# The down linear of the first feed-forward as seven block products

### What is the reference?

```python
def _conv_ffn(h, w_up, conv_w, conv_b, w_down):          # first block
    gate, up = jnp.split(h @ w_up, 2, axis=-1)           # 2 x 2816 features
    gate = _dwconv(gate, conv_w, conv_b)
    return (jax.nn.silu(gate) * up) @ w_down             # (512 x 2816) @ (2816 x 1024)
...
x = x + mod_l[5] * _conv_ffn(h2, ...)
...
return _rmsnorm(x, final_norm_g)
...
h = rms_norm(x, norm_mix_pre[l])                         # second block
proj = h @ w_in[l]                                       # q and k first ("qk2")
```

### What does the change do?

The 2816 x 1024 weight is taken as two by two blocks (11 x 128 inputs by 512 outputs each), and the activations as two halves of features by two halves of tokens. Seven products of such blocks replace the eight. Each product is 11 x 4 weight blocks of 128 x 128 with 256 tokens moving. Five of the seven weights are sums or differences of blocks: GpSimd now makes these `down1_sums` in HBM, 16 of 24 tile sums during the mixer, the rest and the difference during the up linear; the sums for the second feed-forward are made later, from qk2 on. The inputs of products 0 and 1 are split during the up linear, where VectorE also makes the differences that the other products take; those are split two products ahead, during the down linear. Products are added to x, with the gate or its negative, as each ends; product 2 is accumulated onto product 0 in PSUM. The last three tiles of the last product are done block by block. Weight tiles of the down linear go to seven or eight places instead of three, and seven tiles of qk2 too. The squares for the final norm of the first block are made during qk2, those of the next norm during the last two products.

```diff
-    for o in range(KC):
-        l.block("down", "w_ffn_down", o)
+    l.products("down", "w_down1", "down1_sums")
...
+        DOWN_TARGETS = [((FIRST, (0,), -1),), ((SECOND, (0,), 1), (FIRST, (1,), 1)), ((SECOND, (0,), 1),), ((FIRST, BOTH, 1),),
+                        ((SECOND, BOTH, 1),), ((SECOND, (1,), -1), (FIRST, (1,), 1)), ((FIRST, (1,), 1),)]
+        DOWN_BANKS = [(0, 1), (2, 3), (0, 1), (4, 5), (2, 3), (0, 1), (2, 3, 4, 5)]
...
-                linear(W["down"] + 3 * o, 3, b, a_hi, a_lo, (s_a_hi, s_a_lo) if o == 0 else None)
...
+            def down_product(p, j, i):
+                (hi, lo), w = kept_at(W["down"] + PER_PRODUCT * p + j // 2)[0], slice(j % 2 * T + i * P, j % 2 * T + (i + 1) * P)
...
+                opens = j == 0 and columns == HALVES[0] and p != 2
+                dst, high_of, low_of = bank[b][:, columns], a1_hi[:, j, p % 2, :], a1_lo[:, j, p % 2, :]
+                e.matmul(dst, hi[:, w], high_of, start=opens, stop=False, skip_group_check=True)
+                e.matmul(dst, lo[:, w], high_of, start=False, stop=False, skip_group_check=True)
+                return e.matmul(dst, hi[:, w], low_of, start=False, stop=j == HC - 1, skip_group_check=True)
...
+            for n in range(PRODUCTS * PER_PRODUCT - BY_BLOCK):
+                p, part = divmod(n, PER_PRODUCT)
+                e.wait_ge(s_lo, W["down"] + n + 1)
+                for j in range(2 * part, min(2 * part + 2, HC)):
+                    down_inputs(p, j)
+                    for i in range(KC // 2):
+                        done = down_product(p, j, i)
@@ in vector_program
+            for n in range(PRODUCTS * PER_PRODUCT - BY_BLOCK):
+                p, i = divmod(n, PER_PRODUCT)
+                low(kept_beyond(n))
+                if i == PER_PRODUCT - 1:
+                    for at in range(len(DOWN_TARGETS[p])):
+                        add_products(p, at)
+                if p + 2 < PRODUCTS:
+                    down_low(p + 2, i)
@@ in gpsimd_program
+            def sum_of_quarters(n):
+                p, i = list(SUMMED)[n // PER_PRODUCT], n % PER_PRODUCT
+                one, other = SUMMED[p]
+                part = slice(i * SLOT, min((i + 1) * SLOT, HC * T))
+                moved(e.dma_start(down1_sums[SUM_AT[p], :, part], io["w_down1"][one, :, part]))
+                e.wait_ge(*s_w1_moved.at(16 * moves))
+                moved(e.dma_start(down1_sums[SUM_AT[p], :, part], io["w_down1"][other, :, part], accum_op=ALU.add))
```

More of the change, by code:

```diff
@@ L84 @@
 DOWN2_KEPT = KEPT + RESIDENT
+NEXT_KEPT = 5
+BY_BLOCK = 3
 PRODUCTS = 7
@@ L109, in __init__, with products @@
         self.io, self.load, self.tile_load, self.where, self.first, self.n_rows = io, [], [], [], {}, EARLY_ROWS
+    def products(self, group, weights, sums):
+        for p in range(PRODUCTS):
+            w = self.io[weights][PLAIN[p], :, :] if p in PLAIN else self.io[sums][SUM_AT[p], :, :]
+            for i in range(PER_PRODUCT):
+                first, beyond = i * SLOT, min((i + 1) * SLOT, HC * T)
+                self.tile(group, w[:, first:beyond], beyond - first, 2 * i, (beyond - first) // T)
     def row(self):
@@ L177, in load_order @@
         l.block("up2", "w_up2", FC + f)
[L178 to L182, removed]
+    l.products("down2", "w_down2", "down2_sums")
     return l
@@ L430, in two_blocks, with down_places, kept_beyond @@
         low, high = slice(0, P // 2), slice(P // 2, P)
-        down2_sums = nc.dram_tensor("down2_sums", (1 + len(SUMMED), P, HC * T), F32, kind="Internal").ap()
-        loads = load_order({**io, "down2_sums": down2_sums})
+        down1_sums, down2_sums = (nc.dram_tensor(f"down{n}_sums", (1 + len(SUMMED), P, HC * T), F32, kind="Internal").ap() for n in (1, 2))
+        loads = load_order({**io, "down1_sums": down1_sums, "down2_sums": down2_sums})
         W = loads.first
         N_TILES = len(loads.tile_load)
+        def down_places():
+            last_at = {("kept", t % KEPT): t for t in range(W["down"] - KEPT, W["down"])}
+            last_at.update({("input", n): W["down"] - 1 for n in range(RESIDENT)})
+            last_at.update({("next", n): H_FREE for n in range(NEXT_KEPT)})
+            placed = {}
+            for t in range(W["down"], W["qk2"] + 7):
+                kinds = ("kept", "input" if t < H_FREE else "next")
+                places = [("kept", t % KEPT)] if t >= W["qk2"] + 4 else [place for place in last_at if place[0] in kinds]
+                place = min(places, key=lambda of: last_at[of])
+                placed[t], last_at[place] = (place, last_at[place]), t
+            return placed
+        H_FREE = W["down"] + 5 * PER_PRODUCT
+        DOWN_PLACES = down_places()
+        def kept_beyond(n):
+            t = W["down"]
+            while t in DOWN_PLACES and DOWN_PLACES[t][1] <= W["down"] + n:
+                t += 1
+            return t
         def kept_at(t):
             u, n, m = t - W["up"], t - W["out2"], t - W["down2"]
+            if t in DOWN_PLACES:
+                (kind, at), last = DOWN_PLACES[t]
+                if kind == "kept":
+                    return (w_hi[:, at, :], w_lo[:, at, :]), last
+                if kind == "next":
+                    return (next_hi[:, at, :], next_lo[:, at, :]), last
+                return tuple(h[:, 2 * at:2 * at + 2, :].rearrange("p k n -> p (k n)") for h in (h_hi, h_lo)), last
             if u in (0, 1, 6):
@@ L668, in split_count, with added_products, x1_count, down_place @@
             return j + 1 if p < 2 else HC + PER_PRODUCT * (p - 2) + j // 2 + 1
+        DOWN_TURN = (UP_TURN + 2 * FC) % 6
+        QK2_TURN = DOWN_TURN
+        FIRST, SECOND, BOTH = range(KC // 2), range(KC // 2, KC), (0, 1)
+        DOWN_TARGETS = [((FIRST, (0,), -1),), ((SECOND, (0,), 1), (FIRST, (1,), 1)), ((SECOND, (0,), 1),), ((FIRST, BOTH, 1),),
+                        ((SECOND, BOTH, 1),), ((SECOND, (1,), -1), (FIRST, (1,), 1)), ((FIRST, (1,), 1),)]
+        DOWN_BANKS = [(0, 1), (2, 3), (0, 1), (4, 5), (2, 3), (0, 1), (2, 3, 4, 5)]
+        SQUARE_ORDER = ([*FIRST, *SECOND], [*SECOND, *FIRST])
+        def added_products(p):
+            return sum(len(blocks) for targets in DOWN_TARGETS[:p] for blocks, _, _ in targets)
+        def x1_count(half, o):
+            n = 0
+            for p, targets in enumerate(DOWN_TARGETS):
+                for at, (blocks, halves, _) in enumerate(targets):
+                    if half in halves and o in blocks:
+                        n = added_products(p) + at * len(blocks) + blocks.index(o) + 1
+            return n
+        def down_place(p, i):
+            per = KC // 2 // len(DOWN_BANKS[p])
+            return (DOWN_TURN + DOWN_BANKS[p][i // per]) % 6, HALVES[i % per]
+        def act1_count(f):
+            return f + 1 if f < HC else HC + 5 * (f - HC) + 1
+        def a1_part(p, j, count):
+            first, second = slice(j, j + count), slice(HC + j, HC + j + count)
+            early, late = HALVES
+            return {2: a1[:, first, early], 3: a1[:, second, early], 4: a1[:, first, late], 5: apart[:, first, :], 6: a1[:, second, late]}[p]
         def pairs_of_down2(turn):
@@ L1152, in tensor_program, with down_inputs @@
                     linear(W["up"] + o, 1, b, h_hi, h_lo)
[L1153 to L1156, removed]
-                linear(W["down"] + 3 * o, 3, b, a_hi, a_lo, (s_a_hi, s_a_lo) if o == 0 else None)
[L1158 to L1177, removed]
+                freed[b] = (s_up_act, act1_count(o // 2)) if o % 2 else (s_up_conv, o // 2 + 1)
+            turn = DOWN_TURN
+            def down_product(p, j, i):
+                (hi, lo), w = kept_at(W["down"] + PER_PRODUCT * p + j // 2)[0], slice(j % 2 * T + i * P, j % 2 * T + (i + 1) * P)
+                b, columns = down_place(p, i)
+                if j == 0 and columns == HALVES[0]:
+                    free(b)
+                opens = j == 0 and columns == HALVES[0] and p != 2
[3 more added lines that the diff above has]
+                return e.matmul(dst, hi[:, w], low_of, start=False, stop=j == HC - 1, skip_group_check=True)
+            def down_inputs(p, j):
+                e.wait_ge(s_a_hi, split_count(p, j))
+                e.wait_ge(s_a_lo, split_count(p, j))
             def third_sum(half):
@@ L1189, in third_spread @@
                 freed[b] = h_three.plain.at(KC * (half + 1))
[L1191 to L1194, removed]
+            for n in range(PRODUCTS * PER_PRODUCT - BY_BLOCK):
[5 more added lines that the diff above has]
+                        done = down_product(p, j, i)
+                        if j == HC - 1 and i < KC // 2 - 1:
+                            done.then_inc(s_down_block.sem, 1)
+                done.then_inc(s_used, 1)
+                if part == PER_PRODUCT - 1:
+                    for i in (0, 2):
+                        freed[down_place(p, i)[0]] = (s_x1f, added_products(p + 1))
+                if n == 33:
                     third_sum(0)
-                elif k == 6:
+                elif n == 35:
```

(178 more changed lines are left out.)

152 lines of the change are left out of this document (79 added, 73 removed).

### What does the profiler show before the change?

The page is one execution under the profiler, slowest core; times in us unless marked ns, Lnnn a source line. Parts: engine busy times, 40 slices in busy tenths (PEclk is TensorE's granted clock), DMA queues, the critical chain, the costliest instruction groups (busy, mean ns, idle before and its releaser), DMA issues.

```text
span 1341.6 us, 17461 instructions
## 1 busy us (share of the span) xinstructions
PE 1327.0 (99%) x6892; PEld 1104.7 (82%) x6892; DVE 826.3 (62%) x1171; ACT 628.6 (47%) x911; POOL 54.7 (4%) x73
## 2 busy tenths in 40 slices
PE   9999999999999999999999999999999999999998
PEld 6787877898888888889888778788898888888886
DVE  5679875785554443235535554444877856666897
ACT  6646768553333333223434555333734333434764
POOL 0000000000001111111000000000000500000000
PEclk9999999999999999999999999999999999999999
DMA  9834412423367676776232111233504625323763
GB/s 375 313 125 150 148 50 85 151 80 141 141 193 194 181 190 174 202 186 168 82 112 76 67 63 67 71 100 120 189 17 176 256 94 142 110 99 114 227 205 132
DMA packets 55152, 193.46 MB, mean 144 GB/s; under 512 B 6368, under 2 KB 8672, under 8 KB 53664
## 3 DMA queue, kind: packets, MB, share of 16 engines
q1 hardware_dynamic: 46448, 156.04, 34.0%
q0 software_dynamic: 8624, 36.31, 10.7%
HBM read 184.46 MB, written 28.05 MB: 158 GB/s over the span
## 4 chain that ended last, share of the span: by engine, by line
PE 93%; DVE 4%; ACT 1%; issue 1%; DMA 0%; SPq 0%; DVEq 0%; ACTq 0%
PE banks L693 25%; PE banks L697 25%; PE banks L694 25%; PE banks L1450 3%; PE banks L1449 3%; PE banks L1448 3%; PE banks L1014 1%; PE banks L857 1%; PE banks L997 1%; PE banks L868 1%; PE banks L860 1%; PE banks L1269 1%; PE banks L1305 1%; DVE w_lo L2092 1%; PE banks L985 1%
## 5 line engine op out<-in xcount | busy, mean ns | idle before, releaser
L693 PE MATMUL banks<-h_hi,w_hi 128*128 128x512 f32 (+1 forms) x1208 | 457.4, 380 | 0.2 <-issue 0.2
L694 PE MATMUL banks<-h_hi,w_lo 128*128 128x512 f32 (+1 forms) x1208 | 453.4, 377 | 0.0
L697 PE MATMUL banks<-h_lo,w_hi 128*128 128x512 f32 (+1 forms) x1208 | 448.9, 377 | 0.2 <-DVE h_lo L2559 0.2
L2092 DVE TENSOR_TENSOR w_lo<-raw_w,w_hi 128x1024 fp32r<-128x1024 f32 (+2 forms) x212 | 248.8, 1179 | 231.0 <-ACT w_hi L1486 230.8
L1486 ACT ACTIVATE w_hi<-raw_w 128x1024 fp32r<-128x1024 f32 (+2 forms) x212 | 211.4, 1003 | 188.5 <-PE banks L697 161.5
L693 PEld LDWEIGHTS banks<-h_hi,w_hi 128*128 128x128 f32 x1208 | 227.3, 188 | 46.3 <-issue 5.6
L694 PEld LDWEIGHTS banks<-h_hi,w_lo 128*128 128x128 f32 x1208 | 227.4, 188 | 40.3
L697 PEld LDWEIGHTS banks<-h_lo,w_hi 128*128 128x128 f32 x1208 | 224.4, 188 | 42.6 <-DVE h_lo L2559 0.5
L693 PE MATMUL banks<-a_hi,w_hi 128*128 128x512 f32 (+1 forms) x198 | 72.5, 366 | 0.0
L694 PE MATMUL banks<-a_hi,w_lo 128*128 128x512 f32 (+1 forms) x198 | 72.4, 365 | 0.0
L697 PE MATMUL banks<-a_lo,w_hi 128*128 128x512 f32 (+1 forms) x198 | 72.3, 365 | 0.0
(11 more groups left out here) (361 smaller groups left out, 1994.3 us busy)
## 6 DMA issues: line engine op xcount, KB each, us to landing
raw_w<-in_w_ffn_up SPq DMA_DIRECT2D x44, 512.0 KB, 4.3
raw_w<-in_w_up SPq DMA_DIRECT2D x44, 512.0 KB, 4.1
down_sums<-in_w_down POOLq DMA_DIRECT2D x40, 512.0 KB, 5.2
raw_w<-down_sums SPq DMA_DIRECT2D x25, 512.0 KB, 4.2
raw_w<-in_ada_rows SPq DMA_DIRECT2D x24, 512.0 KB, 3.8
early<-in_ada_turned SPq DMA_DIRECT2D x8, 1024.0 KB, 17.5
raw_w<-in_w_gates SPq DMA_DIRECT2D x16, 512.0 KB, 3.2
raw_w<-in_w_ffn_down SPq DMA_DIRECT2D x16, 448.0 KB, 4.2
```

Source lines behind the costliest of these rows:

```text
L693: e.matmul(dst, lhs_hi, rhs_hi, start=first, stop=False)
L694: e.matmul(dst, lhs_lo, rhs_hi, start=False, stop=False)
L697: return e.matmul(dst, lhs_hi, rhs_lo, start=False, stop=last)
L2092: e.tensor_tensor(lo[:, 0:n], raw[:, i % RAW, 0:n], hi[:, 0:n].bitcast(F32), ALU.subtract).then_inc(s_lo, 1)
```

### How fast was the old version?

| | before |
|---|---|
| time, median of 3 runs (lowest to highest) | 1343.61 us (1343.04 to 1344.24) |
| profiled execution, its span | 1342.94 us, 1341.6 us |
| TensorE busy | 1327.0 us (99%), 6892 matmuls |
| weight loads, beside the matmuls | 1104.7 us (82%) |
| VectorE busy | 826.3 us (62%) |
| ScalarE busy | 628.6 us (47%) |
| GpSimd busy | 54.7 us (4%) |
| chain that ended last | TensorE 93%, VectorE 4%, ScalarE 1%, issue 1% |
| moved by DMA | 193.46 MB, mean 144 GB/s |

### What happened to the run time?

Run time went up by 1.3%.

The changed kernel takes 1360.03 us (median of 4 runs, 1359.31 to 1362.08) against 1343.39 us for the kernel before (median of 4 runs beside it): a ratio of 1.0127, 95% interval 1.0114 to 1.0139. It is 1.3% slower.

A forecast was written before the change was run, and what follows sets the result against it. TensorE was taken to bound the kernel at the down linear: 120.5 us become 110.9, a gain of 9.6, less 1 us for waits, giving a forecast of 1334.8 us, range 1332.5 to 1339.5.

The forecast's parts named there:

- The saving on TensorE: Down linear: 924 matmuls of 256 columns take 110.9 us instead of 120.5 us, a gain of 9.6 us.
- VectorE's amount of work: Down linear: splits, low parts, additions to x and the normalization's part keep VectorE busy some 95 of 111 us.
- its 18 us for low parts of activations: Down linear, VectorE: making the low parts of five products' activations takes about 18 us, estimated at the same rate per column.
- the way to a slower kernel: Down linear: VectorE filled beyond 111 us, TensorE waits 12 us for w_lo, kernel ends at 1346 us; chance of slower 0.05.
- the 1 us taken off for waits at the ends of products and at the normalization: Down linear and handover to the next normalization: waits there take 1 us off the 9.6 us gain.
- the DMA share of whole slices: Mixer and up linear: weight sums load DMA there, where its share is 7 tenths at most in the page's slices.

### Why was the prediction wrong?

**The saving on TensorE was sized right.** The prediction put the down linear at 110.9 us of matmuls instead of 120.5, a gain of 9.6. (From 1343.6 us, with 1 us for waits, that makes 1335.0 us and not the 1334.8 stated; nothing hangs on it.) With the tiles paced, the first half's blocks in one go and four sums moved, the down linear took 112.1 us from its first to its last high-by-high matmul, where the kernel before took 121.2: 9.1 us less. In the changed kernel as it was 628 matmuls of 256 columns took 75.30 us, 0.12 us each.

**VectorE's amount of work was not the risk.** The prediction put VectorE at some 95 of 111 us (its 18 us for low parts of activations come to 16.2 at the rate that it names). It named, as the way to a slower kernel, VectorE filled beyond 111 us so that TensorE waits for the low parts of weights. VectorE was busy for 59.9 of 75.3 us while the products ran, and for 6.5 of the 11 us in which TensorE stood still. With the tiles paced, the blocks in one go and four sums moved, which leaves VectorE the same work, it was busy for 88.2 of the 112.5 us of the down linear, and TensorE was without work for half a microsecond of them.

**The step that failed is the 1 us taken off for waits at the ends of products and at the normalization.** In its place stood 16.5 us of waits at the handover to qk2 (the first linear of the second block), with 3.9 us lost behind them at a lower clock. Another 6.2 us were lost in the mixer to the weight sums, whose DMA the prediction put at nothing (each below). The main cause is the order in which ScalarE and VectorE do the handover, and the place of four weight sums, not the amount of work: the same work in another order took 1341.92 us, 18.1 us less than the changed kernel. Of the 16.8 us by which the profiled span grew, 10.6 lie behind the start of the down linear, where the matmuls alone would have given 9.6 us back.

- *The tiles ahead of the norm.* Places for five weight tiles came free at one step. The program then prepared six tiles, and three of them had yet to come through DMA, in 3.8, 1.3 and 0.2 us of ScalarE waiting; the squares of the next norm, of the first half of the tokens, stood behind them, and TensorE, which had the norm's sum next in its own order, waited 10.9 us. With only the squares put ahead, TensorE waited 9.8 us for the reciprocal of the root, which was behind the rest of the burst, and the time was the same (1359.53 us). With the tiles handed out one or two a step and the root ahead of its step's tile, both waits went but for 0.6 us, and the down linear's last high-by-high matmul started 13.4 us earlier. In the changed kernel the squares' input was ready at 604.6 us, and the squares ran at 615.9 and 620.1 us. The Trainium skill says on the page "PSUM — Partial Sum Buffer" (section "Engine vs sequencer instructions") that the queues of ScalarE, VectorE and GpSimd are strict FIFO, and the trace agrees.
- *The first half's blocks ahead of the last additions.* Eight blocks of normalized input for the first half of the tokens, at 1.3 us each, with a qk2 tile among them, kept VectorE from adding the last product to x until 3.7 us after TensorE had made it. With each block's scaling put ahead of the low part of the block before it, and no qk2 tile between them, the wait for the second half's sum fell from 4.5 to 0.2 us and the time by 7.0 us.
- *The clock after a gap.* Behind 11 us in which TensorE hardly worked, its granted clock was 0.50 (1.2 GHz) until 625.7 us and 1.00 (2.4 GHz) after that, a mean of 0.63 over 5 us: matmuls started 0.21 us apart instead of 0.12 at first, and there were 29 instead of some 42, which is 1.6 us more on top of the gap. Behind the second gap the mean was 0.52 over 5.5 us, with 27 matmuls instead of some 46, 2.3 us more. The Trainium skill's page "TensorE: Matmul & The Clock Gate" (section "Wait — 56ns, not 53.3ns?") gives the distance at the 1.2 GHz level as columns over 1.2 GHz; for 256 columns that makes an estimate of 0.213 us, and the trace agrees (0.21 us).
- *The weight sums in the mixer.* The prediction looked at the DMA share of whole slices, 7 tenths at most before, and took that for room. At the mixer's end each weight load is used as soon as it lands, and there the share became 0.94 from 240 to 260 us: two loads took 8.6 and 6.5 us beside the sums, where the median before was 3.2 us and the longest 4.6, and the down linear began 6.2 us late. Of these 4.3 us are one wait of TensorE behind the late weight; the matmuls behind it started 0.43 us apart instead of 0.23, for 3 us at a granted clock of 0.50. Four sums moved into the up linear brought it back to 513.9 us and the time down by 6.1 us.

**What adds up.** The gaps of 10.9, 1.1 (for the reciprocal of the root, behind the first sum) and 4.5 us at the handover, 1.6 and 2.3 us of lower clock, less 9.6 us of matmuls, make 10.8 us; with 6.2 us in the mixer that is 17.0 us, where the spans differ by 16.8 us. With all three orders changed the kernel took 1341.92 us against 1343.36 us: the loss is undone, and 7.8 us of the matmuls' 9.1 us are now spent behind the down linear, most of them on one new wait of 5.7 us at the second weight tile of qk2, which that order made itself, and the lower clock behind it. That the gain can be had whole was not shown.

### What carries over to other kernels?

When a stage is made shorter on the bounding engine, look at the order in which the other engines do the handover to the next stage: a burst of prefetching stands ahead of whatever comes later in the same in-order program, and where it has to wait for DMA, the short work behind it (here squares of half a microsecond) is late by the whole burst. Give prefetches out at the pace at which they are used, and put what the bounding engine waits for next ahead of them, in the same order on each engine that has a part in it. Extra DMA traffic belongs where loads have slack, which a mean share over a slice doesn't tell: ask of each stretch whether a load's landing ends a wait.

### What did the runs show of the hardware?

A matmul with half the columns didn't take half the time: 0.12 us at 256 columns (75.3 us for 628) against 0.22 to 0.23 at 512, each with its own weight load, both at full clock. At the lower level of the clock the same 256-column matmuls started 0.21 us apart (granted clock 0.50, behind the changed kernel's gap of 11 us), less than twice 0.12. In the kernel with paced tiles, blocks in one go and later sums, the granted clock was 0.81 over a gap of 5.6 us with four matmuls in it, and 0.61 over the next 6 us, in which TensorE was busy for 4.75 and made 22 matmuls.
